# Twenty-four conditioning units in four feed-forward stages: five of them moved from the up to the down stage

## The chip, the cores and the metric

One NeuronCore of a Trainium2 chip runs the kernel as a single launch. The metric is the device time in microseconds from the first to the last instruction with what the launch adds around it; lower is better. Engines: TensorE (PE, matmuls; PEld are its weight loads), VectorE (DVE), ScalarE (ACT), GpSimd (POOL), SyncE (SP). Here SP issues the DMAs of the weight ring, and GpSimd those of the conditioning weights.

## The reference, cut to what matters

Two models run one after the other on x of 256 tokens by 1024 channels, all in float32. The first has two layers of state-space and attention mixing, each followed by a gated feed-forward stage. The second has four layers with a different mixer in each, each followed by a feed-forward stage, and is conditioned on a vector c:

```
# first model, l = 0, 1 (the feed-forward stage of a layer)
h = rms_norm(x, norm2_w[l])
g, u = split(h @ w_up[l], 2)                 # 1024 -> 2 * 2816
g = depthwise_conv_centered(g, w, b)         # 3 taps
x = x + (silu(g) * u) @ w_down[l]            # 2816 -> 1024

# second model, per layer l = 0 .. 3
def adaln(c, w, b):
    m = silu(c) @ w + b                      # 1024 -> 6 * 1024
    return split(m, 6)                       # shifts, scales and gates of the layer
```

The product silu(c) @ ada_w[l] has 6 M weights for one vector. Its result for layer l is not needed before that layer starts, so the kernel computes it during earlier stages.

## The kernel before, in words

The kernel is written engine by engine; every engine runs its own list of instructions, and semaphores tie them together. TensorE does all products of activations with weights in "jobs". A job makes 256 output channels; its weights come in "units" of up to 1 MB through a ring of five slots (`sb_ring`), which SP fills in order as soon as TensorE has used the unit five places earlier.

A feed-forward stage has an **up stage** of 22 jobs (11 pairs of gate and value) and a **down stage** of four jobs d0 to d3 with three units each. Most jobs are done with seven products of half size in place of eight. For these, VectorE prepares sums of the weight quarters ("forms", `weight_forms`, lines 3116 to 3121) and of the activations (`row_forms`, lines 3128 to 3133), and afterwards joins the results (`join_plain`, `join_to_x`). TensorE waits for the forms ahead of a unit's products, VectorE waits for TensorE's last product ahead of a join.

**The conditioning.** The product silu(c) @ ada_w of one layer is cut into 24 units (`ADA_UNITS`). For each, GpSimd's queue brings a block of 256 x 1024 weights, 1 MB, into one of three buffers (line 975). VectorE multiplies each of its two halves by a column of silu(c) and adds it to `ada_part` (`ada_unit`, lines 3060 and 3066), which has two places; four units make one place full. Then TensorE adds the 128 partitions up with four small matmuls (`ada_quad`, line 1065), six times per layer. The waits are:

- GpSimd issues the block of a unit when the unit that had the same buffer before is done (`ada_before`, semaphore `ada_acc`);
- VectorE waits for the block to have landed, and at every fourth unit for the sum of two places earlier;
- TensorE waits in `ada_quad` for the fourth unit of the group.

The buffers: the first `ADA_BESIDE_UP` units take turns over three buffers, later ones over buffers 1 and 2 alone, since buffer 0 overlaps with room that the down stage's forms use (line 510).

**Where the units stand.** The four feed-forward stages of the first model's two layers and of the second model's layers 0 and 1 each carry one layer's conditioning. In the up stage VectorE spreads `ADA_BESIDE_UP` = 20 units evenly over the 22 jobs (`beside`, line 3225); TensorE makes a sum after jobs 8, 12, 17 and 21 (`condition`). In the down stage VectorE does two units after the output of d0 is added, then the forms of two weight units, two units more, the join of d1, and, once TensorE has finished d2, its join. TensorE makes the fifth sum ahead of d3's first half and the sixth behind the last products of d2. Then VectorE copies the sums (`ada_copy`), TensorE turns them, and VectorE adds the bias (`ada_finish`). In layers 2 and 3 of the second model the stage (`fast_glu`) has no conditioning in it.

In this text the second feed-forward stage is that of the first model's layer 1, the third and fourth are those of the second model's layers 0 and 1. Units are counted from 0 to 23 within a stage.

Of the kernel before, what the change touches and what calls it, by code (L numbers as in the profile page):

```python
# [64 lines left out]
PAIRS = NH // 2  # L65
ADA_COLS = 6 * D // P
ADA_UNITS = 6 * D // UC
ADA_BESIDE_UP = 20
FAST_FROM = 2
FAST_VALUES = (1, 3, 5, 7, 9)  # L70
FORMS = 3
# [300 lines left out]
def build(nc, a, out):  # L372
    with ExitStack() as ctx:
# [135 lines left out]

        ada_buffer = [c % 3 if c < ADA_BESIDE_UP else 1 + (c + 1) % 2 for c in range(ADA_UNITS)] * L2  # L510
        ada_before = [max((m for m in range(n) if ada_buffer[m] == b), default=None) for n, b in enumerate(ada_buffer)]
# [127 lines left out]
        def quad(bank):  # L639
            return bank[:, :].rearrange("p (t n) -> p t n", t=4)  # L640

        def done_units(job):
            return job[1][-1][0] + 1
# [5 lines left out]
        def glu_jobs(stack, l):  # L649
            up = plan[((f"glu{stack}", l), "up")]  # L650
            return up[0::2], up[1::2], plan[((f"glu{stack}", l), "down")]
# [50 lines left out]
        def form_slot(unit):  # L702
            return form_slots[form_no[unit]]
# [19 lines left out]
        def corners(unit, kt):  # L723

            w, n = slot(unit), kt // 2
            return w[:, 0:n, 0:P], w[:, n:kt, 0:P], w[:, 0:n, P:UC], w[:, n:kt, P:UC]
# [278 lines left out]
        def _(pe):  # L1005
# [53 lines left out]
            def ada_quad():  # L1059

                first = ada_n[0]
                r = first % ADA_UNITS // 4
                pe.wait_ge(s.ada_acc, first + 4)
                for j in range(4):
                    mm = pe.matmul(M[3][32 * j:32 * j + 32, 0:UC], unit_sel[:, 31 - r:63 - r],  # L1065
                                   ada_part[:, first // 4 % 2, j * UC:(j + 1) * UC], start=(r == 0),
                                   stop=(r == ADA_UNITS // 4 - 1))
                mm.then_inc(s.ada_summed, 1)
                ada_n[0] += 4
# [102 lines left out]
            def cross_products(job, u, rows):  # L1172

                unit, _, kt = job[1][u]
                _, a12, _, _ = corners(unit, kt)
                quarter(quad(L[job[0] % 4])[:, 0, :], a12, rows[:, kt // 2:kt, 0:P])

            def last_products(job, u, rows, forms, n_t, cross=True):

                unit, _, kt = job[1][u]  # L1180
                bank = quad(L[job[0] % 4])
                _, _, _, a22 = corners(unit, kt)
                if u == 0:
                    pe.wait_ge(s.mid_read, fast_no[job[0]] + 1)
                if cross:
                    cross_products(job, u, rows)
                pe.wait_ge(s.tform_ready, n_t + 3)
                s2, both = form_slot(unit)
                quarter(bank[:, 3, :], s2[:, 0:kt // 2, :], forms[:, 1, :, :])
                quarter(bank[:, 1, :], both[:, 0, 0:kt // 2, :], rows[:, kt // 2:kt, P:T])  # L1190
                quarter(bank[:, 2, :], a22, forms[:, 3, :, :]).then_inc(s.unit_used, 1)
# [180 lines left out]
            def glu(stack, l, before, ns):  # L1372
                gates, values, downs = glu_jobs(stack, l)
                if stack == 2 and l >= FAST_FROM:
                    fast_glu(l, before, ns)
                    return
                kind = "square" if stack == 1 else "mean"

                def condition(n):
                    if n in (8, 12, 17, 21):  # L1380
                        ada_quad()

                fast_ups(stack, l, before, ns, kind, condition)

                def act_first(k):

                    if k % 2 == 0:
                        products(pe, stack, l, k // 2)

                def conditioning(i):  # L1390

                    pe.wait_ge(s.ada_copied, ada_n[0] // ADA_UNITS)
                    for t in range(2):
                        c0 = UC + t * P
                        mm = pe.transpose(M[3][:, c0:c0 + P], ada_rows[:, t * P:(t + 1) * P], ident[:, :])
                    mm.then_inc(s.ada_turned, 1)

                def row_of(k):
                    return fact[:, k, :]

                def over_f(u):
                    return fact[:, 8 * u:min(8 * u + 8, FT), :], cond_fform[u], tform_no(stack, l, u)

                d0, d1, d2, d3 = downs
                run(d0, row_of, act_first)
                for u in range(3):
                    first_products(d1, u, *over_f(u))
                first_products(d2, 0, *over_f(0))
                for u in range(3):
                    last_products(d1, u, *over_f(u))  # L1410
                first_products(d2, 1, *over_f(1))
                first_products(d2, 2, *over_f(2))
                ada_quad()
                tail = half_steps(d3, row_of, 0)
                fill(tail, 2 * KD)
                for u in range(3):
                    last_products(d2, u, *over_f(u))
                ada_quad()
                for mm in tail:
                    pass  # L1420
                mm.then_inc(s.half_done, 1)
                tail_rest(downs, row_of, kind, 1, conditioning)
# [547 lines left out]
            d0, d1, d2, d3 = plan["ml_out"]  # L1970
# [775 lines left out]
        def _(vec):  # L2746
# [100 lines left out]
            def gather(job, i):  # L2847

                n = due(s.sq_ready)
                if i == 0:  # L2850
                    return
                read_out(vec, job)
                settle()
                vec.wait_ge(s.sq_ready, n)
                step(vec.tensor_tensor(t1[:, 0:2, :], t1[:, 0:2, :], t1[:, 2 * i:2 * i + 2, :], ALU.add))
                settle()
                step(vec.tensor_tensor(t1[:, 2:4, :], x[:, 0:2, :] if i == 1 else t1[:, 2:4, :],
                                       x[:, 2 * i:2 * i + 2, :], ALU.add))
# [214 lines left out]
            def ada_units(count):  # L3073

                for _ in range(count):
                    ada_unit()
# [124 lines left out]
            def glu(stack, l):  # L3201
# [23 lines left out]
                def beside(p):  # L3225

                    ada_units((p + 1) * ADA_BESIDE_UP // len(ups) - p * ADA_BESIDE_UP // len(ups))

# [45 lines left out]
                    gather(downs[0], 0)  # L3274
                ada_units(2)
                more_forms(2)
                ada_units(ADA_UNITS - ADA_BESIDE_UP - 2)
                vec.wait_ge(s.unit_used, done_units(downs[1]))
                if stack == 1:
                    join_plain(downs[1], 1)  # L3280
                else:
                    join_to_x(downs[1], 1, l)
                    gather(downs[1], 1)
                vec.wait_ge(s.unit_used, done_units(downs[2]))
                if stack == 1:
                    join_plain(downs[2], 2)
# [771 lines left out]
```

## Time and profile before

| | |
|---|---|
| time, median of 3 runs | 2402.65 us (2400.97 to 2405.74) |
| profiled execution: its time / its span | 2405.74 us / 2403.9 us |
| TensorE busy | 2379.8 us (99%), 17844 matmuls |
| VectorE busy | 1636.7 us (68%) |
| ScalarE / GpSimd busy | 729.3 us (30%) / 151.8 us (6%) |
| chain that ended last | TensorE 95%, VectorE 2%, issue 1%, DMA 1% |
| moved by DMA | 458.43 MB, mean 191 GB/s |

The chain is the work that ended last, followed back through what released each step. "Busy" of TensorE includes the overlap of matmuls in its pipeline: a single 128x256 matmul is shown with 381 ns, while sixteen in a row take 3.46 us, 0.22 us each; the 128x128 ones take 0.11 us each in a row. One source matmul in float32 shows as two in the trace and so as twice the count. "Idle before" an instruction counts only when the engine had nothing to do. A wait row names the one that released it last.

### The profile page before, as it was taken

What the parts mean: (1) busy time and instruction counts of PE and PEld (TensorE: products, weight loads), DVE (VectorE), ACT (ScalarE), POOL (GpSimd) and SP (SyncE); (2) the same over time, 40 slices, a digit from 0 to 9 for tenths busy, and PEclk for the clock granted to TensorE, in tenths of its full rate; (3) what the DMA queues carried; (4) which work ended last, traced back from release to release, by engine and by line L of the source; (5) the groups of instructions that cost most, each with busy time, mean ns of one, the idle gap of its engine ahead of it and who ended that gap; (6) DMA issues with size and microseconds to landing.
All of it is one profiled execution on the core that took longest, in us unless ns stands there. A gap on an engine that the chain in (4) does not pass through costs nothing.

```text
span 2403.9 us, 42597 instructions
## 1 busy us (share of the span) xinstructions
PE 2379.8 (99%) x17844; PEld 2186.9 (91%) x17844; DVE 1636.7 (68%) x3084; ACT 729.3 (30%) x1473; POOL 151.8 (6%) x268
## 2 busy tenths in 40 slices
PE   9999999999999999999999999999999999999998
PEld 7878999987899998999998899998899999889998
DVE  6653887566289947698744499954477984638983
ACT  3441220144321121533132243223423431544321
POOL 2000010000022000010000021021000000000000
PEclk9999999999999999999999999999999999999999
DMA  7935887574398756498654398754334555335542
GB/s 218 243 88 175 302 293 251 147 188 119 106 310 286 271 180 187 159 314 297 201 174 135 107 324 286 254 186 121 116 114 157 174 168 167 107 110 171 163 163 97
DMA packets 403273, 458.43 MB, mean 191 GB/s; under 512 B 50751, under 2 KB 374776, under 8 KB 403084
## 3 DMA queue, kind: packets, MB, share of 16 engines
q1 hardware_dynamic: 370098, 340.53, 45.4%
q0 software_dynamic: 29936, 112.73, 13.0%
q8 instruction: 142, 2.33, 0.4%
q10 hardware_dynamic: 3050, 2.46, 0.4%
q14 instruction: 47, 0.39, 0.1%
HBM read 451.48 MB, written 1.29 MB: 188 GB/s over the span
## 4 chain that ended last, share of the span: by engine, by line
PE 95%; DVE 2%; issue 1%; DMA 1%; ACT 0%; ACTq 0%; DVEq 0%; SPq 0%
PE job_bank L1034 34%; PE job_bank L1110 33%; PE job_bank L1089 11%; PE mix_bank L1089 4%; PE job_bank L1616 4%; PE mix_bank L1535 1%; PE job_bank L1118 1%; PE mix_bank L1563 1%; PE job_bank L1591 1%; PE mix_bank L1577 1%; PE mix_bank L1065 1%; PE mix_bank L1907 0%; PE job_bank L1340 0%; PE mix_bank L2011 0%; DMA sb_ring<-in_ffn_w_down 0%
## 5 line engine op out<-in xcount | busy, mean ns | idle before, releaser
L1034 PE MATMUL job_bank<-sb_h,sb_ring 128*128 128x256 f32 (+1 forms) x2880 | 645.8, 381 | 0.3 <-DVE sb_h L3375 0.3
L1034 PEld LDWEIGHTS job_bank<-sb_h,sb_ring 128*128 128x128 f32 (+1 forms) x2880 | 535.8, 189 | 83.3 <-issue 11.4
L3066 DVE SCALAR_TENSOR_TENSOR sb_arena<-sb_arena,sb_c_act 128x1024 f32<-128x1024 f32 x168 | 215.3, 1282 | 4.2
L3180 DVE SCALAR_TENSOR_TENSOR sb_arena<-sb_arena,sb_par 128x256 f32<-128x256 f32 x440 | 204.4, 505 | 8.8 <-ACT sb_arena L2189 4.9
L1110 PE MATMUL job_bank<-sb_t,sb_ring 128*128 128x128 f32 x1536 | 203.6, 275 | 1.2 <-DVE sb_ring L3116 1.2
L1110 PE MATMUL job_bank<-sb_h,sb_ring 128*128 128x128 f32 x1440 | 190.5, 275 | 0.0
L1110 PEld LDWEIGHTS job_bank<-sb_t,sb_ring 128*128 128x128 f32 x1536 | 187.3, 192 | 1.4 <-DVE sb_ring L3116 1.4
L1089 PE MATMUL job_bank<-sb_h,sb_ring 128*128 128x128 f32 x1600 | 184.1, 275 | 1.4 <-ACT sb_h L2502 1.4
L1110 PEld LDWEIGHTS job_bank<-sb_h,sb_ring 128*128 128x128 f32 x1440 | 179.2, 192 | 4.3 <-issue 1.6
L1089 PEld LDWEIGHTS job_bank<-sb_h,sb_ring 128*128 128x128 f32 x1600 | 181.2, 192 | 1.8 <-issue 1.6
L1110 PE MATMUL job_bank<-sb_t,sb_arena 128*128 128x128 f32 x1320 | 174.9, 275 | 0.8 <-DVE sb_arena L3121 0.8
L1110 PEld LDWEIGHTS job_bank<-sb_t,sb_arena 128*128 128x128 f32 x1320 | 160.9, 192 | 0.9 <-DVE sb_arena L3121 0.9
L1110 PE MATMUL job_bank<-sb_arena,sb_ring 128*128 128x128 f32 x1216 | 150.8, 275 | 0.0
L2189 ACT ACTIVATE sb_arena<-sb_arena,sb_par 128x256 f32<-128x256 f32 x220 | 120.2, 593 | 100.2 <-DVE sb_arena L3148 99.2
L3121 DVE TENSOR_TENSOR sb_arena<-sb_ring,sb_arena 128x1024 f32<-128x1024 f32 (+1 forms) x119 | 143.1, 1203 | 4.1
L1110 PEld LDWEIGHTS job_bank<-sb_arena,sb_ring 128*128 128x128 f32 x1216 | 143.7, 192 | 0.4
L3037 DVE SCALAR_TENSOR_TENSOR sb_arena<-sb_arena,sb_par 128x256 f32<-128x256 f32 x282 | 126.5, 485 | 5.4
L975 POOL DMA_DIRECT2D sb_arena<-in_ada_w x96 | 69.3, 722 | 889.1 <-DVE sb_arena L3066 603.5
L2095 ACT ACTIVATE sb_arena<-job_bank 128x512 f32<-128x512 f32 x63 | 37.5, 598 | 255.7 <-PE job_bank L1034 231.8
L1110 PE MATMUL job_bank<-sb_arena 128*128 128x128 f32 x860 | 108.8, 275 | 0.0
L3116 DVE TENSOR_TENSOR sb_ring<-sb_ring 128x512 f32<-128x512 f32 (+1 forms) x139 | 93.6, 674 | 20.2 <-DMA sb_ring<-in_ffn_w_down 15.2
L1034 PE MATMUL job_bank<-sb_arena,sb_ring 128*128 128x256 f32 x480 | 105.1, 380 | 0.0
(530 smaller groups left out, 3346.9 us busy)
## 6 DMA issues: line engine op xcount, KB each, us to landing
sb_arena<-in_ada_w POOLq DMA_DIRECT2D x96, 1024.0 KB, 7.1
sb_ring<-in_ffn_w_up SPq DMA_DIRECT2D x88, 1024.0 KB, 5.2
sb_ring<-in_w_up SPq DMA_DIRECT2D x44, 1024.0 KB, 7.1
sb_ring<-in_ffn_w_down SPq DMA_DIRECT2D x32, 1024.0 KB, 5.4
sb_ring<-in_w_in SPq DMA_DIRECT2D x24, 1024.0 KB, 6.6
sb_ring<-in_w_down SPq DMA_DIRECT2D x16, 1024.0 KB, 5.6
sb_ring<-in_hg_w_in SPq DMA_DIRECT2D x16, 1024.0 KB, 5.5
sb_ring<-in_ml_w_up SPq DMA_DIRECT2D x16, 1024.0 KB, 5.6
```

The lines of the kernel that those rows point to most:

```text
L975: pool.dma_start(ada_w[:, ada_buffer[n], :, :], src).then_inc(ada_in[ada_buffer[n]], 16)
L1034: mm = pe.matmul(o, st, mv, start=(k0 + k == 0 and t == 0), stop=(k0 + k == kn - 1), skip_group_check=True)
L1089: mm = pe.matmul(o[:, t, c], w[:, k, t * P:(t + 1) * P], rhs(k0 + k)[:, c], start=(k0 + k == 0 and t == 0 and (half == 0 or bank is not No ...
L1110: mm = pe.matmul(o, st[:, k, :], mv[:, k, :], start=(first and k == 0), stop=(k == n - 1), skip_group_check=True)
L1616: mm = pe.matmul(bank[:, t, :], slot(unit)[:, k, t * P:(t + 1) * P], mixed(u * KD + k), start=(u == 0 and k == 0 and t == 0), stop=(u == 1 ...
L2095: act.activation(dst, pair(L[job[0] % 4]), func).then_inc(bank_read[job[0] % 4], 1)
L2189: ins = act.activation(fcv[:, i % 2, v, :], fraw[:, i % 2, v, 0:T], ACT.Identity, bias=b, scale=w)
L3037: i = vec.scalar_tensor_tensor(out=o, in0=ins_[j], scalar=ws[j], in1=o, op0=ALU.mult, op1=ALU.add)
L3066: ins = vec.scalar_tensor_tensor(out=o, in0=w, scalar=col, in1=o, op0=ALU.mult, op1=ALU.add)
L3116: vec.tensor_tensor(a21, a21, a22, ALU.add).then_inc(s.form_first, 1)
L3121: vec.tensor_tensor(both[:, :, 0:n, :], right, s2[:, 0:n, :].unsqueeze(1).to_broadcast([P, 2, n, P]), ALU.subtract).then_inc(s.form_last, 1)
L3180: ins = vec.scalar_tensor_tensor(out=o, in0=fraw[:, i % 2, v, j:j + T], scalar=pcol(column, (l * FFN_TAPS + j) * width + c), in1=o, op0=AL ...
```

## The change

It sets `ADA_BESIDE_UP` from 20 to 15. With it, units 15 to 19 leave VectorE's up stage, and the units from 15 on (it was: from 20 on) use only the buffers 1 and 2. TensorE's sums in the up stage are three, after jobs 9, 15 and 21. In the down stage VectorE still does two units, forms, two units, and the join of d1; behind that join it now does the five that are left and then waits for d2. TensorE makes the fourth sum where the fifth stood, the fifth between the second and the third unit of d2's last products, and the sixth behind them.

```diff
--- before.py
+++ after.py
@@ -65,7 +65,7 @@
 PAIRS = NH // 2
 ADA_COLS = 6 * D // P
 ADA_UNITS = 6 * D // UC
-ADA_BESIDE_UP = 20
+ADA_BESIDE_UP = 15
 FAST_FROM = 2
 FAST_VALUES = (1, 3, 5, 7, 9)
 FORMS = 3
@@ -1377,7 +1377,7 @@
                 kind = "square" if stack == 1 else "mean"
 
                 def condition(n):
-                    if n in (8, 12, 17, 21):
+                    if n in (9, 15, 21):
                         ada_quad()
 
                 fast_ups(stack, l, before, ns, kind, condition)
@@ -1413,8 +1413,10 @@
                 ada_quad()
                 tail = half_steps(d3, row_of, 0)
                 fill(tail, 2 * KD)
-                for u in range(3):
+                for u in range(2):
                     last_products(d2, u, *over_f(u))
+                ada_quad()
+                last_products(d2, 2, *over_f(2))
                 ada_quad()
                 for mm in tail:
                     pass
@@ -3274,13 +3276,14 @@
                     gather(downs[0], 0)
                 ada_units(2)
                 more_forms(2)
-                ada_units(ADA_UNITS - ADA_BESIDE_UP - 2)
+                ada_units(2)
                 vec.wait_ge(s.unit_used, done_units(downs[1]))
                 if stack == 1:
                     join_plain(downs[1], 1)
                 else:
                     join_to_x(downs[1], 1, l)
                     gather(downs[1], 1)
+                ada_units(ADA_UNITS - ADA_BESIDE_UP - 4)
                 vec.wait_ge(s.unit_used, done_units(downs[2]))
                 if stack == 1:
                     join_plain(downs[2], 2)
```

In the listings `sb_c_act` is silu(c), so instructions with it are conditioning units, two of them each, so `x2` is one unit; L3140/L3142 is the first step of a join, L3116/L3118 of a weight form. On VectorE, in the fourth stage's down stage from the second set of forms to the join of the third job, before:

```order
L3116 TENSOR_TENSOR sb_ring<-sb_ring 128x3x128
L3119 TENSOR_TENSOR sb_arena<-sb_ring 128x384
L3121 TENSOR_TENSOR sb_arena<-sb_ring,sb_arena 128x2x384
L3066 SCALAR_TENSOR_TENSOR sb_arena<-sb_arena,sb_c_act 128x1024 x4
L3140 TENSOR_TENSOR sb_kept<-sb_kept 128x128
L3153 TENSOR_TENSOR sb_kept<-job_bank,sb_kept 128x512
L3157 SCALAR_TENSOR_TENSOR sb_x<-sb_kept,sb_ada,sb_x 128x256 x2
L2855 TENSOR_TENSOR sb_t<-sb_t 128x512
L2857 TENSOR_TENSOR sb_t<-sb_x 128x512
L3140 TENSOR_TENSOR sb_stats<-sb_stats 128x128
L3153 TENSOR_TENSOR sb_stats<-job_bank,sb_stats 128x512
L3157 SCALAR_TENSOR_TENSOR sb_x<-sb_stats,sb_ada,sb_x 128x256 x2
```

and now:

```order
L3068 SCALAR_TENSOR_TENSOR sb_arena<-sb_arena,sb_c_act 128x1024 x4
L3142 TENSOR_TENSOR sb_kept<-sb_kept 128x128
L3155 TENSOR_TENSOR sb_kept<-job_bank,sb_kept 128x512
L3159 SCALAR_TENSOR_TENSOR sb_x<-sb_kept,sb_ada,sb_x 128x256 x2
L2857 TENSOR_TENSOR sb_t<-sb_t 128x512
L2859 TENSOR_TENSOR sb_t<-sb_x 128x512
L3068 SCALAR_TENSOR_TENSOR sb_arena<-sb_arena,sb_c_act 128x1024 x2
L3062 TENSOR_SCALAR sb_arena<-sb_arena,sb_c_act 128x1024
L3068 SCALAR_TENSOR_TENSOR sb_arena<-sb_arena,sb_c_act 128x1024 x7
L3142 TENSOR_TENSOR sb_stats<-sb_stats 128x128
```

Two units stay in front of the join of d1 (x4), and five stand between it and the join of d2, which begins in the last row.

On TensorE, the end of d2 in the same stage (L1065 is a sum over `sb_unit_sel`; L1089 is d3), before:

```order
L1110 MATMUL job_bank<-sb_arena,sb_ring 128x128 x4
L1110 MATMUL job_bank<-sb_arena 128x128 x8
L1110 MATMUL job_bank<-sb_arena,sb_ring 128x128 x8
L1110 MATMUL job_bank<-sb_arena 128x128 x8
L1110 MATMUL job_bank<-sb_arena,sb_ring 128x128 x7
L1110 MATMUL job_bank<-sb_t,sb_arena 128x128 x3
L1110 MATMUL job_bank<-sb_arena 128x128 x3
L1110 MATMUL job_bank<-sb_t,sb_ring 128x128 x3
L1065 MATMUL mix_bank<-sb_arena,sb_unit_sel 32x256 x4
L1089 MATMUL job_bank<-sb_arena,sb_ring 128x128 x28
```

and now:

```order
L1110 MATMUL job_bank<-sb_arena,sb_ring 128x128 x4
L1110 MATMUL job_bank<-sb_arena 128x128 x8
L1110 MATMUL job_bank<-sb_arena,sb_ring 128x128 x8
L1110 MATMUL job_bank<-sb_arena 128x128 x8
L1110 MATMUL job_bank<-sb_arena,sb_ring 128x128 x4
L1065 MATMUL mix_bank<-sb_arena,sb_unit_sel 32x256 x4
L1110 MATMUL job_bank<-sb_arena,sb_ring 128x128 x3
L1110 MATMUL job_bank<-sb_t,sb_arena 128x128 x3
L1110 MATMUL job_bank<-sb_arena 128x128 x3
L1110 MATMUL job_bank<-sb_t,sb_ring 128x128 x3
L1065 MATMUL mix_bank<-sb_arena,sb_unit_sel 32x256 x4
L1089 MATMUL job_bank<-sb_arena,sb_ring 128x128 x28
```

The fifth sum, which stood ahead of d3, now stands between the second and the third unit of d2; the last is still directly ahead of the rest of d3's first half, and the fourth sum has taken the fifth's old place.

## Rows read from the trace of the kernel before

**Rows 1.** The page, part 1: busy time, share and instructions of two engines.

```profile
PE 2379.8 (99%) x17844; PEld 2186.9 (91%) x17844; DVE 1636.7 (68%) x3084; ACT 729.3 (30%) x1473; POOL 151.8 (6%) x268
```

**Rows 2.** Sums by stretch: up stages one to four, down stage of the fourth.

```profile
core 0: us, PE busy (x) PEld busy (x) DVE busy (x) ACT busy (x) POOL busy (x), PEclk, DMA share, GB/s
224.00:373.60 149.60, 149.60 (x1199) 143.02 (x1197) 128.68 (x192) 33.22 (x66) 15.00 (x21) 1.00 0.88 306
658.90:813.20 154.30, 151.48 (x1208) 144.33 (x1206) 140.03 (x192) 33.13 (x67) 28.48 (x32) 1.00 0.87 299
994.00:1148.30 154.30, 154.30 (x1091) 143.59 (x1089) 133.99 (x213) 57.34 (x112) 15.02 (x21) 1.00 0.86 298
1379.00:1533.50 154.50, 154.50 (x1093) 143.79 (x1092) 141.45 (x213) 57.54 (x113) 31.47 (x46) 1.00 0.88 302
1533.50:1612.50 79.00, 78.43 (x626) 75.06 (x623) 53.92 (x90) 11.06 (x23) 4.55 (x9) 1.00 0.60 196
```

**Rows 3.** Timeline of TensorE, second up stage: one wait of three.

```profile
start us, us, engine line op out<-in xcount [idle before <-releaser]
...
742.58 1.16 PE L1110 MATMUL job_bank<-sb_t,sb_ring 128*128 128x128 f32 x8 [1.24 <-DVE sb_ring L3116]
```

**Rows 4.** Line L975, the loads of the conditioning blocks, all 96.

```profile
DMA to landing us min/median/max: 5.5/7.1/12.2
```

**Rows 5.** Timeline, fourth up stage: a unit's end and the next block's issue.

```profile
1534.80 2.60 DVE L3066 SCALAR_TENSOR_TENSOR sb_arena<-sb_arena,sb_c_act 128x1024 f32<-128x1024 f32 x2
...
1537.70 0.72 POOL L975 DMA_DIRECT2D sb_arena<-in_ada_w  x1 [12.59 <-DVE sb_arena L3066]
```

**Rows 6.** Timeline of VectorE, down stage of the fourth.

```profile
1558.48 0.74 DVE L3060 TENSOR_SCALAR sb_arena<-sb_arena,sb_c_act 128x1024 f32<-128x1024 f32 x1
1559.26 4.00 DVE L3066 SCALAR_TENSOR_TENSOR sb_arena<-sb_arena,sb_c_act 128x1024 f32<-128x1024 f32 x3
...
1566.46 0.69 DVE L3119 TENSOR_TENSOR sb_arena<-sb_ring 128x512 f32<-128x512 f32 x1 [2.61 <-PE job_bank L1110]
...
1572.51 0.56 DVE L3116 TENSOR_TENSOR sb_ring<-sb_ring 128x384 f32<-128x384 f32 x1 [4.10 <-DMA sb_ring<-in_ffn_w_down]
...
1574.58 5.31 DVE L3066 SCALAR_TENSOR_TENSOR sb_arena<-sb_arena,sb_c_act 128x1024 f32<-128x1024 f32 x4
...
1583.32 0.69 DVE L2857 TENSOR_TENSOR sb_t<-sb_x 128x512 f32<-128x512 f32 x1
```

**Rows 7.** Timeline of TensorE, same stretch: the sixth sum.

```profile
1592.00 0.64 PE L1065 MATMUL mix_bank<-sb_arena,sb_unit_sel 128*32 128x256 f32 x8
```

**Rows 8.** Timeline, down stages one to three: last units, join's end, sixth sum.

```profile
412.91 5.31 DVE L3066 SCALAR_TENSOR_TENSOR sb_arena<-sb_arena,sb_c_act 128x1024 f32<-128x1024 f32 x4
...
419.24 0.69 DVE L3169 TENSOR_TENSOR sb_x<-sb_x,sb_stats 128x512 f32<-128x512 f32 x1
...
431.50 0.64 PE L1065 MATMUL mix_bank<-sb_arena,sb_unit_sel 128*32 128x256 f32 x8
...
852.54 5.31 DVE L3066 SCALAR_TENSOR_TENSOR sb_arena<-sb_arena,sb_c_act 128x1024 f32<-128x1024 f32 x4
...
858.88 0.69 DVE L3169 TENSOR_TENSOR sb_x<-sb_x,sb_kept 128x512 f32<-128x512 f32 x1
...
871.06 0.64 PE L1065 MATMUL mix_bank<-sb_arena,sb_unit_sel 128*32 128x256 f32 x8
...
1197.77 0.69 DVE L2857 TENSOR_TENSOR sb_t<-sb_x 128x512 f32<-128x512 f32 x1
...
1206.19 0.64 PE L1065 MATMUL mix_bank<-sb_arena,sb_unit_sel 128*32 128x256 f32 x8
```

**Rows 9.** Sums by stretch: the ring's traffic, and a fallen clock.

```profile
1587.00:1598.00 11.00, 11.00 (x102) 10.47 (x101) 3.58 (x7) 1.01 (x2) 0.00 (x0) 1.00 0.82 260
2092.30:2095.70 3.40, 3.38 (x12) 3.02 (x13) 0.96 (x1) 1.40 (x2) 0.00 (x0) 0.50 0.00 0
```

**Rows 10.** Timeline of TensorE: the wait ahead of the fallen clock.

```profile
2092.32 1.22 PE L2011 MATMUL mix_bank<-sb_arena,sb_from_s 128*128 128x256 f32 x2 [2.03 <-DVE sb_arena L3951]
```

## The prediction, on record before the run

> **What bounds the kernel now.** I read first the busy shares of the page: TensorE is busy for 2379.8 of 2403.9 us, VectorE for 1636.7 [rows 1]. So a gain can only come from the 24 us in which TensorE is idle, while work that makes it wait is paid in full. Next the sums by stretch of the four feed-forward stages that the change touches [rows 2]. Each has an up stage of about 150 us. TensorE is idle there in only one of the four: the second stage's up stretch has 151.48 us busy of 154.30, so 2.82 us lost; the other three lose nothing. The down stage of the fourth shows 78.43 of 79.00 us, VectorE 53.92. In the second stage's up stretch there are three waits on weight forms that VectorE makes late, the longest 1.24 us [rows 3].
>
> Then I looked at what feeds the moved work. A conditioning unit is two VectorE instructions over a 1 MB weight block, brought by GpSimd's queue. From issue to landing the 96 blocks took 5.5 / 7.1 / 12.2 us (least, median, most) [rows 4]. A unit takes VectorE 2.60 us, the block for the next one in the same buffer is issued 0.3 us after it ends (1534.80 + 2.60 = 1537.40; issue at 1537.70) [rows 5].
>
> **The change, part by part.** *Amounts.* All 24 units and all six sums per layer stay; TensorE, VectorE and the DMA queues carry the same work. Per stage five units (5 x 2.6 = 13 us of VectorE) go from the up to the down stage, and one of TensorE's six sums with them.
>
> *Up stage.* Lighter VectorE and fewer transfers beside the weights (DMA share 0.86 to 0.88 [rows 2]). TensorE can get back at most the 2.82 us. I take all of it as a gain, since 13 us less in front of those forms is far more than the 1.24 us by which the longest was late. Bounds: 0 and -2.8 us. One sum of TensorE, 0.6 us [rows 7], leaves the up stage and returns later in the down stage: zero in the total.
>
> *Down stage, up to the join of the second job.* VectorE's order is: two units, two sets of forms, two units, join. This is unchanged; only the numbers of the units differ (15 to 18 counted from 0, where it was 20 to 23). Does VectorE now come to it earlier, having been relieved? In the fourth stage it waited 2.61 us for TensorE at 1566.46 and 4.10 us for a down weight at 1572.51, after which the last two units ran from 1574.58 to 1579.9 and the join ended at 1584.0 [rows 6]. The load waits for a ring slot that TensorE frees, so this point hangs on TensorE, not on VectorE's lead. I take it as not moved.
>
> *Down stage, the five units after the join (19 to 23).* Before, nothing stood here: VectorE had done its last unit at 1579.9 and TensorE asked for it at 1592.00 [rows 6, 7]. Now five units stand between the join of the second and of the third job, and the sixth sum waits for the last. From unit 15 on only two buffers take turns (1, 2, 1, 2, ...), so block n is issued only when unit n-2 is done. Unit 19's block is issued at 1577.2 + 0.3 and lands by 1583.1 at the quick 5.6 us, before the join ends: unit 19 runs 1584.0 to 1586.6. Then two links follow, 19 to 21 to 23, each of 0.3 us issue, the transfer, and 2.6 us of VectorE. Units 20 and 22 run inside these links in the other buffer. With the median 7.1 us a link is 10.0 us, and unit 23 ends at 1586.6 + 20.0 = 1606.6. TensorE would reach the sixth sum at 1592.0 + 0.6 (one sum more now stands ahead of it in this stage) = 1592.6. Wait: 14.0 us. The fifth sum stands ahead of it by the third unit's 24 matmuls of 0.11 us, at about 1589.2; it needs unit 19 (1586.6) and does not wait.
>
> *The other stages* [rows 8]. Third: join ends 1198.5, unit 19 at 1201.1, unit 23 at 1221.1, asked for at 1206.8: 14.3 us. First and second: the join is shorter, so unit 19 waits for its own block. First: unit 17 ends 415.5, block 415.8 + 5.6 = 421.4, unit 19 ends 424.0, unit 23 at 444.0, asked for at 432.1: 11.9 us. Second: 855.1, 861.0, 863.6, 883.6 against 871.7: 11.9 us. Together 52.1 us.
>
> *Which transfer time.* The low end is 5.5 us in each link: 1.6 x 2 x 4 = 12.8 us less, 39.3 us. The high end I set at 9 us, between median and most: 15.2 us more, 67.3 us. The quick end belongs to an idle DMA. Here it isn't: at 1587 to 1598 the ring's weights alone take a DMA share of 0.82 at 260 GB/s [rows 9], just when blocks 21 and 22 would travel; so the median of an up stage, where both also travel together, is the nearest row.
>
> The Trainium skill ("DMA: Bandwidth & Descriptors", Anatomy of one DMA — SWDGE (gpsimd) path) fits such a transfer at about 2.0 us plus bytes over 436 GB/s, an estimate of 4.4 us for 1 MB. This case's trace is slower, 5.5 us at the least [rows 4]. By the page's figure the eight links would be 2.7 us shorter each and the four waits about 31 us.
>
> *Behind the wait.* Queued behind the five units on VectorE are the join of the third job, the copy of the sums and the norm's sums. They were released by TensorE's last products at 1592 before; now they start when the last unit ends, as the sixth sum does. Both sides resume together, as before, so nothing more is added there, and the weight ring only gets time to fill. What is added is the clock. At 2092.3, behind a wait on VectorE of 2.03 us, the row shows a granted clock of 0.50 for 3.4 us, that is 1.2 GHz [rows 9, 10]; half of 3.4 is 1.7 us lost. A wait of 12 to 14 us is longer than any in this trace. I add 1.7 us for each of the four, 6.8 us; bounds 0 (no fall) and 13.6 us (twice as long).
>
> *Sum.* 52.1 + 6.8 - 2.8 = 56.1 us. The profiled execution took 2405.74 us (span 2403.9 and 1.8 around it): 2461.8. That execution lies 3.1 us above the median of 2402.65, so against the median it is **2459 us**.
>
> **Rivals.**
> A. *Heavier contention.* The blocks take 9 us or more, since ring loads fill the same stretch, and the clock comes back late. 67.3 + 10 - 2.8 = about +75: 2477 us. For it: up-stage transfers reached 12.2 us. Against: the ring fills only its free slots and then stops while TensorE waits, so the last block travels nearly alone.
> The Trainium skill (the same page, SWDGE vs HWDGE vs iDMA) has each DMA engine take turns between the software and the hardware queues, which would halve the pace of blocks 21 and 22 while the ring loads; by it this rival or the forecast, not the quick end.
> B. *The blocks are there in time*, only VectorE's own work counts: five units are 4 x 2.6 + 2.03 = 12.5 us (the one that begins a sum has a first step of 0.74 us [rows 6]). Fourth: 1584.0 + 12.5 - 1592.6 = 3.9; third 4.2; second 0.5; first 0.3. 8.9 - 2.8 = +6: 2409 us. For it: no unit of the trace before waits for its block. Against: block 23 can't be issued before unit 21 is done.
> C. *Faster.* The relieved VectorE reaches the join so early that unit 23 is done by the time TensorE asks, and only the up stage's gain remains: 2402.65 - 2.8 = 2400 us. It decides from a lead of about 14 us in the third and fourth and 12 us in the first and second stage. For it: 13 us of work left the up stage. Against: VectorE already waits for TensorE and for the ring's weight just before that join [rows 6].
> D. *No change*: a partial lead plus the quick transfers, waits of 1 us or so per stage that the up stage's 2.8 us offsets; about 2403 us. Nothing in the rows asks for it.
> That the change does not do what it says can be left aside: the listed order of the change shows five units behind the join.
>
> **How the numbers follow.** Forecast 0.68, A 0.18, B 0.08, C 0.03, D 0.03. The forecast's own ends, quick transfers with no fall of the clock to slow ones with a double one, are 39.3 - 2.8 = +37 (2439) and 67.3 + 13.6 = +81 (2484). Eight in ten I see in 2439 to 2480: it takes in A's value and leaves out B, C and D and the very end. A measurement of this kernel tells 0.2%, about 5 us, from no change. Faster by more is C without its full size, 0.03; within 0.2% is the rest of C, D and a little of B, 0.04; slower 0.93.
>
> **What would show it.** Right: a wait of TensorE on VectorE's unit step ahead of the sixth sum in each of the four down stages, 10 to 16 us long, the longer ones in the third and fourth; VectorE idle between units 20 and 23, released by GpSimd's DMA; blocks 21 and 23 issued about 10 us apart; granted clock 0.50 just after each wait; the 2.8 us of the second up stage gone. Wrong: units 19 to 23 back to back (then B), the join some 10 us earlier against TensorE (then C), or VectorE waits for blocks of 9 us (then A). A gain in the up stages beyond 3 us would mean that I misread them as full.

## The result and the profile after

| | before | changed |
|---|---|---|
| time, median | 2402.79 us (4 runs, 2400.97 to 2405.74) | 2470.44 us (4 runs, 2467.91 to 2472.54) |
| ratio to before | | 1.028, 95% interval 1.0262 to 1.0298 |
| profiled execution, time / span | 2405.74 / 2403.9 us | 2469.12 / 2467.3 us |

The change costs 67.7 us by the medians and 63.4 us between the two profiled executions. The forecast was +56 us, 2459 us in a range of 2439 to 2480. The page of the changed kernel, the line that answers to [rows 1] and the two of its part 2 that show the clock and the transfers:

```profile
PE 2386.7 (97%) x17844; PEld 2192.7 (89%) x17844; DVE 1637.6 (66%) x3084; ACT 729.3 (30%) x1473; POOL 151.8 (6%) x268
...
PEclk9999999899999989999989999989999999999999
DMA  7835777474387766477754377664334544434552
```

TensorE's work is nearly the same, 2386.7 us busy where it was 2379.8, but its span is 63.4 us longer, so its idle time rose from 24.1 to 80.6 us. The clock row, all nines before, has four eights in the places of the down stages. The waits of TensorE name the cause (columns: who waited for whom, us in total, times, longest):

```profile
PE mix_bank L1065 <- DVE sb_arena L3068: 60.6, 4, 16.0
```

Four waits, one per stage, 60.6 us together. L1065 is the sum of the conditioning units, and L3068 VectorE's unit step. This row did not exist before. The fourth stage, which answers to [rows 6, 7], first VectorE, then GpSimd, then TensorE (columns: start and duration in us, then the idle time before and what ended it):

```profile
1619.69 0.56 DVE L3118 TENSOR_TENSOR sb_ring<-sb_ring 128x384 f32<-128x384 f32 x1 [6.09 <-DMA sb_ring<-in_ffn_w_down]
...
1621.75 5.48 DVE L3068 SCALAR_TENSOR_TENSOR sb_arena<-sb_arena,sb_c_act 128x1024 f32<-128x1024 f32 x4
...
1630.66 0.69 DVE L2859 TENSOR_TENSOR sb_t<-sb_x 128x512 f32<-128x512 f32 x1
1631.27 2.60 DVE L3068 SCALAR_TENSOR_TENSOR sb_arena<-sb_arena,sb_c_act 128x1024 f32<-128x1024 f32 x2
...
1642.18 2.60 DVE L3068 SCALAR_TENSOR_TENSOR sb_arena<-sb_arena,sb_c_act 128x1024 f32<-128x1024 f32 x2 [6.32 <-DMA sb_arena<-in_ada_w]
1645.43 2.60 DVE L3068 SCALAR_TENSOR_TENSOR sb_arena<-sb_arena,sb_c_act 128x1024 f32<-128x1024 f32 x2 [0.65 <-DMA sb_arena<-in_ada_w]
1651.06 2.60 DVE L3068 SCALAR_TENSOR_TENSOR sb_arena<-sb_arena,sb_c_act 128x1024 f32<-128x1024 f32 x2 [3.02 <-DMA sb_arena<-in_ada_w]
...
1653.97 0.69 DVE L3155 TENSOR_TENSOR sb_stats<-job_bank,sb_stats 128x512 f32<-128x512 f32 x1
...
1634.17 0.71 POOL L975 DMA_DIRECT2D sb_arena<-in_ada_w  x1 [5.91 <-DVE sb_arena L3068]
1636.16 0.71 POOL L975 DMA_DIRECT2D sb_arena<-in_ada_w  x1 [1.27 <-DVE sb_arena L3068]
1645.08 0.71 POOL L975 DMA_DIRECT2D sb_arena<-in_ada_w  x1 [8.21 <-DVE sb_arena L3068]
...
1636.92 0.83 PE L1110 MATMUL job_bank<-sb_t,sb_ring 128*128 128x128 f32 x6
1653.72 1.08 PE L1065 MATMUL mix_bank<-sb_arena,sb_unit_sel 128*32 128x256 f32 x8 [15.96 <-DVE sb_arena L3068]
```

Read it from the end. TensorE finishes d2's last products at 1637.8 and then waits 15.96 us. The sum starts when the unit of 1651.06 ends. That unit stood idle 3.02 us for its block, which GpSimd issued at 1645.08, as soon as the unit of 1642.18 was done; and that one had waited 6.32 us for a block issued at 1634.17, when the first unit behind the join (1631.27, 2.60 us) was done. These are the two links of the forecast: 1633.9 to 1644.8 and on to 1653.7, 10.9 and 8.9 us, so 19.8 where 20.0 was forecast. The join of the third job (the step at 1653.97 is its second) starts with TensorE's sum and not behind it.

The granted clock around this wait, and in the up stages, which answers to [rows 2, 9] (columns: us, busy us of PE, PEld, DVE, ACT and POOL, PEclk, DMA share, GB/s):

```profile
673.00:826.50 153.50, 153.50 (x1231) 147.46 (x1230) 129.10 (x185) 35.37 (x69) 24.32 (x27) 1.00 0.78 263
1640.30:1653.70 13.40, 0.00 (x0) 0.00 (x0) 7.75 (x7) 0.00 (x0) 0.71 (x1) 0.50 0.77 291
1653.70:1657.30 3.60, 3.58 (x20) 2.78 (x21) 2.63 (x6) 0.63 (x1) 0.00 (x0) 0.50 0.02 5
1657.40:1661.00 3.60, 3.60 (x35) 3.60 (x34) 0.72 (x2) 0.00 (x0) 0.00 (x0) 1.00 0.00 0
```

The second up stage is full now, 153.50 of 153.50 us. The clock is at 0.50, 1.2 GHz, in the second part of the wait and for 3.6 us of work behind it: 20 matmuls in that stretch against 35 in the next of the same length.

Matched instruction by instruction (the same 17652 matmuls beside the conditioning sums), TensorE's list moves against that of before like this:

| where | shift |
|---|---|
| first to fourth sixth sum, with the clock's fall behind it | +17.9, +16.1, +17.5, +17.7 us |
| second up stage | -3.6 us |
| everything else (2 us of it in the mixer behind the second stage) | -2.2 us |
| sum | +63.4 us |

Of the 69.2 us in the first row, 60.6 are the four waits. The other 8.6 are nearly all the clock's: each sixth sum takes 1.08 us where it took 0.64, and behind it the list grows by another 2.4, 1.1, 1.5 and 1.2 us, 8.0 in all.

### The profile page after: what moved, and what is told of

Its sections match the earlier page's. It is cut to its first block and busy times, and to the rows that moved or that the text cites. A ratio compares the mean times of both kernels' runs of the same rounds, so it can differ in the third digit from the quotient of the medians.

```text
span 2467.3 us, 42597 instructions
## 1 busy us (share of the span) xinstructions
PE 2386.7 (97%) x17844; PEld 2192.7 (89%) x17844; DVE 1637.6 (66%) x3084; ACT 729.3 (30%) x1473; POOL 151.8 (6%) x268
## 3 DMA queue, kind: packets, MB, share of 16 engines
q0 software_dynamic: 29936, 112.73, 12.7%
## 5 line engine op out<-in xcount | busy, mean ns | idle before, releaser
L3068 DVE SCALAR_TENSOR_TENSOR sb_arena<-sb_arena,sb_c_act 128x1024 f32<-128x1024 f32 x168 | 215.7, 1284 | 51.9 <-DMA sb_arena<-in_ada_w 48.1
L1089 PE MATMUL job_bank<-sb_h,sb_ring 128*128 128x128 f32 x1600 | 184.1, 275 | 1.4 <-ACT sb_h L2504 1.4
L1089 PEld LDWEIGHTS job_bank<-sb_h,sb_ring 128*128 128x128 f32 x1600 | 181.2, 192 | 1.8 <-issue 1.6
L975 POOL DMA_DIRECT2D sb_arena<-in_ada_w x96 | 69.1, 720 | 1001.1 <-DVE sb_arena L3068 734.8
L3118 DVE TENSOR_TENSOR sb_ring<-sb_ring 128x512 f32<-128x512 f32 (+1 forms) x139 | 93.6, 674 | 24.0 <-DMA sb_ring<-in_ffn_w_down 18.0
L2101 ACT ACTIVATE sb_t<-sb_x 128x512 f32<-128x512 f32 (+1 forms) x55 | 29.9, 544 | 256.3 <-DVE sb_x L2879 49.1
```

Source lines behind the costliest of these rows:

```text
L975: pool.dma_start(ada_w[:, ada_buffer[n], :, :], src).then_inc(ada_in[ada_buffer[n]], 16)
L1089: mm = pe.matmul(o[:, t, c], w[:, k, t * P:(t + 1) * P], rhs(k0 + k)[:, c], start=(k0 + k == 0 and t == 0 and (half == 0 or bank is not No ...
L2101: act.activation(t1[:, 2 * i:2 * i + n, c], x[:, 2 * i:2 * i + n, c], ACT.Square).then_inc(s.sq_ready, 1)
L3068: ins = vec.scalar_tensor_tensor(out=o, in0=w, scalar=col, in1=o, op0=ALU.mult, op1=ALU.add)
L3118: vec.tensor_tensor(a21, a21, a22, ALU.add).then_inc(s.form_first, 1)
```

## The experiments

All of them are changes of the changed kernel but for the one on the tap weights.

**Two units behind the join.**

```diff
-ADA_BESIDE_UP = 15
+ADA_BESIDE_UP = 18
```

> The changed kernel with 18 units in the up stage, so two units (22, 23) and not five stand behind the join of d1. Theory L (each link of issue, transfer and unit is about 10 to 11 us, and the wait is the number of links times that, less the 12.7 to 13.8 us that TensorE leaves): no link follows unit 22 or 23 behind the join, so no wait at the sixth sum and a clock that stays up. What remains is the up stage's relief; the changed kernel's second up stage was 3.6 us shorter. Expected 2399 us (2397 to 2402) against 2403. Rival V (VectorE's own work behind the join is what TensorE waited for): 4.6 us of work also fits, so the same time. Rival P (the new places of TensorE's sums cost something by themselves, and the four waits would be there with fewer units too): waits of some us at the fifth or sixth sum remain, above 2410 us.

Measured: 2404.59 us against 2403.10, ratio 1.0003 (0.9994 to 1.0012), no change. There is no wait at the fifth or the sixth sum and no fall of the clock behind one. So rival P's waits do not come: the loss begins with the number of units behind the join. The expected 2399 us was a miss: the second up stage gained, but TensorE waits elsewhere, 0.9 and 0.5 us for down weights and 0.6 us for forms in the last two stages:

```profile
PE job_bank L1089 <- DMA sb_ring<-in_ffn_w_down: 0.9, 1, 0.9
PE job_bank L1110 <- DVE sb_arena L3123: 0.6, 1, 0.6
PE job_bank L1110 <- DMA sb_ring<-in_ffn_w_down: 0.5, 1, 0.5
```

The run changes one thing more than it was meant to. TensorE's sums stay where they fit 15 units in the up stage, and with 18 there VectorE waits for them, 21.2 us in eight waits, since `ada_part` has only two places. Whether these waits cause the short ones of TensorE was not tried.

**Three units behind the join.** (`ADA_BESIDE_UP = 17`)

> The changed kernel with 17 units in the up stage, three units behind the join of d1. Theory L: one link, from unit 21 to unit 23, ends 10 to 11 us earlier than the two links of the changed kernel, so waits of about 4 to 5 us at the sixth sum in each of the four stages, 18 us in all, with a clock loss of 0 to 1.7 us each: 2402.8 - 3.6 + 18 + 3 = 2420 us (2412 to 2428). Rival V: three units are 7.3 us of VectorE's work, which fits into the 11 to 12 us it was idle there before: no wait, 2399 us.

Measured: 2419.59 us against 2403.10, ratio 1.0068 (1.0054 to 1.0081). Three units are 7.3 us of work for VectorE and fit into its idle time, and yet there are four waits. The waits row of TensorE, and VectorE behind the join of the third stage:

```profile
PE mix_bank L1065 <- DVE sb_arena L3068: 14.2, 4, 3.8
...
1212.92 2.60 DVE L3068 SCALAR_TENSOR_TENSOR sb_arena<-sb_arena,sb_c_act 128x1024 f32<-128x1024 f32 x2 [3.92 <-DMA sb_arena<-in_ada_w]
```

The last unit idles 3.92 us for its block, so rival V is out, and theory L's one link is there. That the time is so exactly the expected 2420 us is partly luck: the waits are 14.2 us where 18 were expected, and the clock is at 0.50 for 16 us of work behind them, which costs about 8 us (half of it) where 3 were expected. VectorE also waits for TensorE's sum ahead of unit 20 in three stages here (1.4 to 2.1 us), as in the run before.

**Four units behind the join.** (`ADA_BESIDE_UP = 16`)

> The changed kernel with 16 units in the up stage, four behind the join of d1 (20 to 23). Theory L: again one link (21 to 23), but unit 21 is now the second behind the join, so about 2 to 3 us later than with three behind it, whose waits were 3.6 to 4.0 us: 6 to 7 us per stage, 26 us in all, clock 1 to 2 us each: 2402.8 - 3.4 + 26 + 6 = 2431 us (2425 to 2438). A theory by which each unit behind the join costs the same share of the changed kernel's loss (67.6 us over five, from two at zero: 22 us each from the third on) would give 2448 us.

Measured: 2442.70 us against 2403.07, ratio 1.0169 (1.0154 to 1.0185): a miss, 12 us above theory L's value and 5 below the even share's. It lies outside the range. The waits of TensorE, and VectorE in the third stage:

```profile
PE mix_bank L1065 <- DVE sb_arena L3068: 30.7, 4, 10.2
...
1220.02 2.61 DVE L3068 SCALAR_TENSOR_TENSOR sb_arena<-sb_arena,sb_c_act 128x1024 f32<-128x1024 f32 x2 [5.22 <-DMA sb_arena<-in_ada_w]
1224.28 2.61 DVE L3068 SCALAR_TENSOR_TENSOR sb_arena<-sb_arena,sb_c_act 128x1024 f32<-128x1024 f32 x2 [1.65 <-DMA sb_arena<-in_ada_w]
```

The waits are 30.7 us where I expected 26. The two last blocks are now issued 2.7 us apart, and the last takes 8.2, 8.4, 9.1 and 9.5 us to land in the four stages. The clock, at 0.50 for 3.6 to 6 us of work behind each, costs 9.5 us (half of those stretches) where I had put 6. The mechanism stands, both sizes were too small: a link depends on what flies beside it.

**More buffers for the late blocks in the third and fourth stage.**

```diff
-ada_buffer = [c % 3 if c < ADA_BESIDE_UP else 1 + (c + 1) % 2 for c in range(ADA_UNITS)] * L2
+ada_buffer = [c % 3 if c < ADA_BESIDE_UP or l == 3 else (c + 1) % 4 if l == 2 else 1 + (c + 1) % 2
+              for l in range(L2) for c in range(ADA_UNITS)]
+ada_spare = arena[:, spare_at:spare_at + 8 * UC]...      # the fourth place; line cut, and its uses
```

> The changed kernel with the same order of instructions, but in the third stage the late blocks take turns over four places (a spare 8 KB per partition is used as the fourth), in the fourth stage over three; the first two stages keep their two. Theory L: with four places block 23 follows unit 19, with three block 22 follows unit 19 and block 23 unit 20, so one link stays on the path: wait of 4 to 5 us in the third stage (there VectorE's own 12.5 us behind the join is as long), 7 to 8 us in the fourth, 14.6 to 15 in the first and second as now. 19 us of waits and 1 to 3 us of clock less: 2449 us (2444 to 2454). Rival V: all four waits stay at 15 to 16 us, 2470 us. Rival C (contention: more blocks in flight take each other's time, so the last block lands as late as now): third and fourth wait 12 us or more, above 2462 us.

Measured: 2455.46 us against 2403.10, ratio 1.0211 (1.0195 to 1.0226), 15 us less than the changed kernel; 2449 was expected, and 2455 is just outside the range of 2444 to 2454; the four runs spread over 2447 to 2457. TensorE at the sixth sum in the third and fourth stage, with VectorE's last units (L1072, L3075 and L3069 are the lines L1065, L3068 and L3062 here):

```profile
1243.14 1.08 PE L1072 MATMUL mix_bank<-sb_arena,sb_unit_sel 128*32 128x256 f32 x8 [5.83 <-DVE sb_arena L3075]
...
1232.89 0.75 DVE L3069 TENSOR_SCALAR sb_arena<-sb_arena,sb_c_act 128x1024 f32<-128x1024 f32 x1
1233.67 9.41 DVE L3075 SCALAR_TENSOR_TENSOR sb_arena<-sb_arena,sb_c_act 128x1024 f32<-128x1024 f32 x7
...
1641.49 1.08 PE L1072 MATMUL mix_bank<-sb_arena,sb_unit_sel 128*32 128x256 f32 x8 [9.84 <-DVE sb_arena L3075]
...
1635.01 2.60 DVE L3075 SCALAR_TENSOR_TENSOR sb_arena<-sb_arena,sb_c_act 128x1024 f32<-128x1024 f32 x2 [2.70 <-DMA sb_arena<-in_ada_w]
1638.83 2.60 DVE L3075 SCALAR_TENSOR_TENSOR sb_arena<-sb_arena,sb_c_act 128x1024 f32<-128x1024 f32 x2 [1.22 <-DMA sb_arena<-in_ada_w]
```

In the third stage all units run back to back and VectorE idles for no block; the wait is down to 5.83 us, which is VectorE's own work. In the fourth, with three places, the last two idle 2.70 and 1.22 us, and the wait is 9.84 us. The first two stages, left as they were, still wait 14.9 and 14.4 us. So one trace holds the effect at three numbers of places: it is the turn of the buffers that makes the wait. Both are longer than I expected (4 to 5 and 7 to 8 us). The join ended only 6.9 and 6.6 us ahead of TensorE's last products there, where it was 7.7 and 8.0 in the kernel before; the fourth stage of the changed kernel shows the same (below).

**The blocks 19 to 23 left out.**

```diff
+if c >= ADA_BESIDE_UP + 4:      # GpSimd: no transfer
+    n += 1
+    continue
```

> The changed kernel without the transfers of the blocks 19 to 23 in each stage: VectorE and TensorE do all their work, on what lies in the buffers. This leaves out 20 of the 96 transfers, so the conditioning values are not those of the reference. Theory L: VectorE's own work remains, 12.5 us behind the join: waits of about 0.5 to 1.5 us in the first and second, 4 to 6 us in the third and fourth stage, 11 us in all, the clock falling in two at most: 2402.8 - 3.6 + 11 + 1 = 2411 us (2406 to 2416). Rival V: 2470 us.

Measured: 2415.87 us against 2403.10, ratio 1.0053 (1.0040 to 1.0067); the range reached to 2416. The waits of TensorE (L1069 is the sum here):

```profile
PE mix_bank L1069 <- DVE sb_arena L3072: 12.5, 4, 5.9
```

12.5 us of waits is what VectorE's own work behind the join costs; the blocks are the other 48 of 60.6 us. Rival B had put the first at 8.9 us.

**The five units left out altogether.** (neither blocks nor VectorE's work on them)

> The changed kernel without the five units behind the join: neither their blocks nor VectorE's work on them (the conditioning values are not those of the reference; TensorE's sums stay). Both theories: no wait at the sixth sum. What is left is the up stage's relief alone. If it is worth the 3.6 us by which the second up stage got shorter, 2399 us; if other places lose as much, as in the run with two units behind the join (2404.6 us), then 2403 us, and the loss is not due to the late units.

Measured: 2399.91 us against 2403.07, ratio 0.9986 (0.9977 to 0.9995). Without the late units the change is worth 3.2 us; 2.8 was forecast. TensorE's sums stand here where the change puts them, and it waits at none of them, so their new places cost nothing: this settles rival P.

**TensorE kept busy in the wait.** Identity matmuls ahead of the sixth sum, first 55:

```diff
+for _ in range(55):
+    pe.matmul(M[3][:, 2 * P:3 * P], ident[:, :], ident[:, :], start=False, stop=True, skip_group_check=True)
 ada_quad()
```

> The changed kernel with 55 matmuls of the identity (128x128, 0.22 us each, 12.3 us) on TensorE ahead of the sixth sum, into a part of the bank that is written anew later. They fit into the wait of about 15 us and should add nothing to it. Theory: the granted clock of 0.50 that the trace shows in the second half of each wait, and for 3.4 to 6.3 us behind it, comes from the wait itself, and costs about 6 us over the four stages (TensorE's own list against that of before grows by 2.4, 1.1, 1.5 and 1.2 us behind the waits). Filled waits then keep the clock at 1.00 and the time falls to about 2464 us (2462 to 2466) from 2470. Rival: the fall costs nothing, as VectorE sets the pace behind the wait, and the time stays at 2470 us or grows by what does not fit.

Measured: 2469.37 us (2466.34 to 2476.72) against 2403.07, ratio 1.0281 (1.0265 to 1.0296): inconclusive. 12.7 us of waits were left over in the four stages, up to 5.1 us, and the clock still fell behind three of them, to 0.50 for 3.4, 6.1 and 3.2 us of work. Half of that, 6.4 us, is not much less than the 8.0 us in the changed kernel, so little was to be gained. So I filled them up with 66:

> As the run with 55 identity matmuls, now 66 (14.8 us), so that the waits of 14.6 to 16.1 us are filled nearly to the end and leave TensorE idle for about 1 us or less. Theory: with no idle stretch long enough the clock stays at 1.00 behind all four, and the 6 to 8 us of it are gone: 2470.4 - 7 = 2463.5 us (2461 to 2466). Rival: the fall of the clock costs nothing since VectorE sets the pace behind the wait: 2470 us.

Measured: 2463.53 us (2461.76 to 2466.16) against 2403.26, ratio 1.0250 (1.0236 to 1.0264). The waits row and TensorE in the fourth stage:

```profile
PE mix_bank L1065 <- DVE sb_arena L3071: 2.9, 3, 1.9
...
1634.65 14.90 PE L1421 MATMUL mix_bank<-sb_ident 128*128 128x128 f32 x132
1651.41 0.64 PE L1065 MATMUL mix_bank<-sb_arena,sb_unit_sel 128*32 128x256 f32 x8 [1.85 <-DVE sb_arena L3071]
1651.98 6.52 PE L1089 MATMUL job_bank<-sb_arena,sb_ring 128*128 128x128 f32 x56
```

The clock stayed at 1.00 through all four stages (the sum takes 0.64 us, where it took 1.08 in the changed kernel), and with 59 us more work on TensorE the kernel is 6.9 us faster than the changed one. That is the price of the clock by the medians, 2470.44 - 2463.53; the slowest of these runs (2466.16) is faster than the fastest of the changed kernel (2467.91). The matched rows had put it at 8.0 us.

**The tap weights made later, on the kernel before.**

```diff
 for c in range(ADA_UNITS):
-    if c >= 8:
+    if c >= 8 and layer != L1 - 1:
         next(beside, None)
...
+if layer == L1 - 1:
+    pool.wait_ge(s.ada_acc, n)
+    for _ in beside:
+        pass
```

> The kernel before with one edit on GpSimd: the five tensor operations of 1.98 us that make the convolution's tap weights no longer stand between the block loads 8 to 12 of the second stage, but behind its last unit, when VectorE is idle for 11.6 us. Theory: VectorE stands still while GpSimd works on such an operation (instructions of 0.28, 0.69 and 1.79 us take 2.65, 2.58 and 3.83 us when one overlaps), five of them in a row are 10 us, and that is why only the second up stage loses time, not the number of 20 units. Then the waits of 2.8 us go and the time is 2399.5 us (2398 to 2401), less than 2403 by 0.1 to 0.2%. Rival: the 20 units are what made VectorE late, and with the taps moved the waits of 2.8 us remain: 2403 us.

Measured: 2399.71 us (11 runs) against 2403.07 (21 runs), ratio 0.9984 (0.9975 to 0.9993): faster than both kernels. In the kernel before, GpSimd and VectorE at one of the five operations:

```profile
729.54 1.98 POOL L951 TENSOR_TENSOR sb_arena<-sb_mask,sb_arena 128x1024 f32<-128x1024 f32 x1
...
728.76 0.69 DVE L3244 TENSOR_TENSOR sb_stats<-job_bank,sb_stats 128x512 f32<-128x512 f32 x1
729.49 2.58 DVE L3246 TENSOR_TENSOR sb_arena<-sb_arena,sb_stats 128x512 f32<-128x512 f32 x1
```

The VectorE operation of 128x512 ahead takes 0.69 us; the next one, of the same shape, runs beside GpSimd's and takes 2.58. It is recorded as starting 0.05 us before GpSimd's and is the one held all the same. At all five it is so: the VectorE instruction starts 0.05 to 0.56 us before GpSimd's and ends 0.16 to 0.56 us behind it. In the run with the taps moved, GpSimd makes the five in one go, in 10.11 us, and the second up stage is full:

```profile
853.80 10.11 POOL L951 TENSOR_TENSOR sb_arena<-sb_mask,sb_arena 128x1024 f32<-128x1024 f32 x5 [16.43 <-DVE sb_arena L3070]
...
658.00:812.00 154.00, 154.00 (x1225) 147.11 (x1224) 132.03 (x196) 34.55 (x69) 18.32 (x27) 1.00 0.89 306
```

So the 2.8 us of [rows 2, 3] came from GpSimd's operations together with 20 units, and either is enough to get them back. The rival, that the 20 units alone made VectorE late, falls.

The Trainium skill ("SBUF — State Buffer", Who interferes with whom) says that a VectorE instruction with both inputs in SBUF and a GpSimd instruction that reads SBUF exclude each other for the whole instruction. The rows agree in size: 0.69 + 1.98 = 2.67 against 2.58 us.

## Why the prediction came out as it did

The chain that it described, two turns of two buffers behind the join of d1 in each of four stages, is what the trace shows, and the experiments bear it out. Its sum was 11.6 us low by the medians and 7.3 us low between the profiled executions, which is made up of terms of both signs: the waits 8.5 us more (60.6 against 52.1), what is added at and behind them 1.8 more (8.6 against 6.8), the up stages 0.8 us better, and 2.2 us less elsewhere, of which the forecast said nothing. The other 4 us come from single executions: the one profiled of the kernel before lies 3 us above its median, the one of the changed kernel 1.3 below.

1. *Full up stages, 2.8 us to gain.* Right: 3.6 us in the trace, 3.2 us with the five units left out.
2. *The join is not moved.* Nearly right in the first three, wrong in the fourth stage, and to the other side than rival C's: not earlier but later. From the end of the two units ahead of the join to TensorE's last products there were 12.2 us before and 10.5 us after. The row that answers to the 4.10 us wait of [rows 6] has 6.09 us: the ring's weight took 8.1 us to land instead of 6.1, with a conditioning block in flight beside it for 6.2 us (4.0 before). GpSimd's weights for the next layer's gates, which hang on the block loads, now fall into this stage; that they shifted the loads is likely and not shown. I had moved GpSimd's loads in my reckoning, not what stands between them.
3. *Unit 19 to 23, two links of 10.0 us.* The chain is right, its size too small in three stages: 21.9, 22.2, 20.7 and 19.8 us for both links. The blocks of the two links took 7.3 and 8.7 us in the first stage, 7.8 and 8.2 in the second, 5.9 and 8.9 in the third, 8.0 and 5.9 in the fourth, 7.6 us in the mean where I took 7.1. In the third stage unit 22, whose block took 9.3 us, was done only 3.8 us before the block of unit 23 landed; a little more and the other buffer's chain would have set the pace. Waits forecast 11.9, 11.9, 14.3 and 14.0 us; in the trace 14.8, 14.5, 15.3 and 16.0. Of the 8.5 us difference 5.1 are later ends of unit 23 against the join, and 3.1 come from when TensorE asked (0.9 us earlier in the first stage, 2.2 in the fourth, see 2 and 4). So the fourth stage has the longest wait although its links were the shortest.

What I had wrong in the size is the argument that the ring stops while TensorE waits and the last block travels nearly alone. The ring does stop issuing, but its last two loads fly on: in the third stage, issued at 1231.31 and 1234.75, they took 10.8 and 12.8 us to land, until 1247.5. The stretches in which block 23 travels, one per stage (DMA share and GB/s at the end):

```profile
434.70:443.40 8.70, 0.00 (x0) 0.00 (x0) 2.57 (x2) 0.00 (x0) 0.68 (x1) 0.54 0.90 316
888.60:896.90 8.30, 0.00 (x0) 0.00 (x0) 2.57 (x2) 0.00 (x0) 0.71 (x1) 0.54 0.94 331
1238.40:1247.40 9.00, 0.00 (x0) 0.00 (x0) 2.59 (x3) 0.00 (x0) 0.71 (x1) 0.50 0.92 341
1645.10:1651.00 5.90, 0.00 (x0) 0.00 (x0) 2.57 (x2) 0.00 (x0) 0.70 (x1) 0.50 0.92 335
```

In the first three a ring load is under way for at least 7.2 us of it, and the block takes 8.2 to 8.9 us; in the fourth only for the first 3.5 us, and the block takes 5.9. The DMA share is about as high in all four, so it does not tell them apart.

4. *TensorE asks 0.6 us later, since a sum moved.* Wrong in the first stage: the sum had left the up stage, so TensorE came 1 us earlier into the down stage and not later out of it; it finished d2's products at 431.3, not 432.1.
5. *Clock, 1.7 us each, 6.8 us.* Right in sum: 6.9 us with the waits filled, 8.0 by the matched rows. The one row that I took it from had 3.4 us at 0.50; behind the four waits it was 6.3, 3.4, 4.5 and 3.6 us, so part of the agreement is luck. The clock was at 0.50 within the wait already.
6. *Joins and sums resume together, nothing is added.* Right: no other wait of TensorE grew by more than 1 us behind the four.
7. *Rivals.* B fell with the three units behind the join and with the blocks left out, though its 8.9 us are really 12.5; C by the join that did not come earlier; D with them. A was right that ring loads fill the same stretch, which my argument against it denied, but in no stage did both links' blocks take the 9 us that it needed.

About 2 us that the profiled execution of the changed kernel gained in the mixer behind the second stage are not explained; the run with two units behind the join shows 0.3 us there, so it may be the spread of single executions. Nor was it tried what the waits would be with the ring's loads held back during the two links, so how much of a block's 8 to 9 us is their traffic is read from the rows above and not shown by a run.

## What to carry to other kernels

Work that is moved off a full stage is not moved by its engine time alone: count in how many buffers its data takes turns, and put (number of turns behind the last cover) times (issue, transfer and use) against the room; here five units had 12.5 us of work and 20 to 22 us of turns. Two units behind the join made TensorE wait at no sum, three cost 4 us per stage, four 10 and five 17. Look also at what is already in flight when such a transfer starts: beside ring loads issued earlier a block took 8 to 9 us here where the median is 7. Where an engine with all its work in one stage is late only in one of four like stages, look for what another engine does there and nowhere else, before moving work away.

## What the runs showed of the hardware

- In the changed kernel, 1 MB blocks on GpSimd's queue took 5.5 us to land at the least and 7.2 us in the median of 96. In the run with four units behind the join the last block of a stage, issued 2.7 us behind another and with the ring loading, took 8.2 to 9.5 us.
- TensorE's granted clock was at 0.50 (1.2 GHz) for 3.4 to 6.3 us of work behind each of the four waits of about 15 us, and about as long (3.4 to 6.1 us) behind waits of 3.4 to 3.8 us in the run with three units. It was at 1.00 behind the wait of 1.85 us with the identity matmuls ahead of it.
- 14.9 us of identity matmuls in each of the four waits made the whole kernel 6.9 us faster; 12.3 us of them, which left up to 5.1 us of a wait, gained nothing that the runs tell from the changed kernel.
- An operation of GpSimd on 128x1024 floats, 1.98 us, held back the VectorE instruction beside it until it ended, also ones of 0.28 us (2.65 and 2.70 us).
